# A decoder block on eight cores: Q and V projections of the next head group issued inside the attention loop of the current one

## The chip, the cores and the metric

The kernel runs on all 8 cores of one Trainium2 chip. Each core takes half of one batch entry (2048 of its 4096 positions) and runs the same program on its own data; the cores exchange nothing. The metric is the device time of the slowest core in microseconds (us). TensorE (PE) does the matmuls, VectorE (DVE) and ScalarE (ACT) empty PSUM and do elementwise work, GpSimd (POOL) does a little elementwise work on SBUF, SyncE (SP) issues the DMAs. An engine runs its own instructions in the order in which the program wrote them and waits on semaphores of the others.

## The reference, cut to what matters

One layer with two token mixers. Branch A is attention in three head groups of eight heads of width 64, with (window, dilation) = (128, 1), (512, 4), (2048, 16): a query attends to 129 keys that lie `dilation` positions apart. Branch B is a gated recurrence and is not touched by the change.

```
proj = x @ w_in + b_in          # columns: q, k, v of 3 groups, gates, recurrence inputs
q, k = rope(q), rope(k)         # rotary embedding, 64 wide
for g, (window, dilation) in ((128,1), (512,4), (2048,16)):
    o_g, lse_g = softmax attention over [previous block, current block] of 128 keys,
                 positions regrouped by residue mod dilation
attn = sum_g softmax(lse)_g * o_g ;  y_a = (attn * silu(g_attn)) @ w_attn_proj
out = layer_norm(alpha * x + (gate_a * y_a + gate_b * y_b) @ w_out + b_out)
```

## The kernel before, in words

Three stages stand behind one another with a barrier between them: attention, the recurrence, and the output products with the layer norm. The change touches the first alone (about 79 to 872 us of the trace).

Four **pairs** of heads are handled in turn, and in each pair the three groups, so there are twelve iterations; I call them by their dilation d = 1, 4, 16. Before the first group of a pair stands the SiLU gate ("gate", 4 tiles, lines 380 to 391). An iteration then has these parts, in this order on every engine:

- **K** (396 to 415): a tile is 8 matmuls of 512 columns into one of the two PSUM banks pA0, pA1 (`inproj`, line 294), a ScalarE copy with bias (360), a GpSimd multiply by the cosine table (362), a permuting matmul into the one bank pB (366), a VectorE multiply by the sine table (368) and a VectorE add into the key buffer (371). There are 4 tiles for the core's own positions and a halo tile (128 columns for d = 1, 512 for d = 4) or 4 more tiles (d = 16). The matmul of line 366 and what follows it (together the **rope** of a tile) are put off by one tile: `defer` stores them and the next `inproj` runs them through `flush`.
- **Q** (416 to 422): 4 tiles of the same kind; the last add is two adds of 64 partitions each.
- **V** (423 to 452): 4 tiles plus a halo tile, or 8; only a ScalarE copy follows (429).
- **Transposes** (455 to 468): groups of four 128 by 128 transposes into the one bank pT and a VectorE copy (441); 5 groups, 8 for d = 16.
- **Attention** (471 to 541): 16 steps. `emit_S` issues scores (492, 493) into a ring of four banks, pS0, pS1, pA0, pA1, each followed by a ScalarE exp (495), two key tiles ahead; `emit_XY` issues 8 small matmuls (519, 520) that sum values (X) and denominators (Y). After every fourth step VectorE moves X and Y into two accumulators: copies for d = 1 (529), adds for d = 4 and 16 (531). X and Y alternate between two sets of banks, (pX, pY) and (pB, pT).

After d = 16 the pair is finished on VectorE by a reciprocal of 2048 columns, a multiply and a scaled multiply (543 to 545). Weights come through `load_w`: it takes the next entry of the list WORDER, and issues the DMA and the ScalarE cast (220) of the weights two entries on. Three weight buffers and two staging buffers rotate.

## Time and profile before

| | us |
|---|---|
| median of 3 runs | 1620.68 (1619.4 to 1622.49) |
| the profiled execution, its own time | 1623.28 |
| span of its slowest core (core 6) | 1621.8 |
| spans of the eight cores | 1605.0 to 1621.8 |
| granted TensorE clock of the cores, mean | 0.902 to 0.908 |
| TensorE busy | 1195.0 (74%) |
| VectorE busy | 958.4 (59%) |
| ScalarE busy | 751.7 (46%) |

The busy shares are means over three different stages. A granted clock of 1.00 means 2.4 GHz and of 0.50 means 1.2 GHz. In the rows below, a timeline row names the start, the busy time, the engine, the line, what is written and read, a count, and in brackets how long the engine had been idle and what ended that.

### The profile page before, as it was taken

What the parts mean: (1) busy time and instruction counts of PE and PEld (TensorE: products, weight loads), DVE (VectorE), ACT (ScalarE), POOL (GpSimd) and SP (SyncE); (2) the same over time, 40 slices, a digit from 0 to 9 for tenths busy, and PEclk for the clock granted to TensorE, in tenths of its full rate; (3) what the DMA queues carried; (4) which work ended last, traced back from release to release, by engine and by line L of the source; (5) the groups of instructions that cost most, each with busy time, mean ns of one, the idle gap of its engine ahead of it and who ended that gap; (6) DMA issues with size and microseconds to landing.
All of it is one profiled execution on the core that took longest, in us unless ns stands there. A gap on an engine that the chain in (4) does not pass through costs nothing.

```text
span 1621.8 us, 23271 instructions; the slowest of 8 cores (1605.0 to 1621.8 us)
## 1 busy us (share of the span) xinstructions
PE 1195.0 (74%) x7067; PEld 566.5 (35%) x7156; DVE 958.4 (59%) x1171; ACT 751.7 (46%) x1343; POOL 244.3 (15%) x184
## 2 busy tenths in 40 slices
PE   0179875898758897588984888888882899992553
PEld 0034433444434354243451333333330344440221
DVE  0256556565465664746736788888884233331887
ACT  2244434444344343343441888888893332322321
POOL 1122110222102220012300000000000000001776
PEclk9699987899878998799987999999996899996887
DMA  8921000110001100001001000000004201105342
GB/s 244 292 96 40 14 27 14 40 40 15 26 14 40 40 27 14 27 27 40 14 2 52 27 26 26 15 27 27 27 1 154 80 29 51 40 1 189 135 143 91
DMA packets 24168, 90.53 MB, mean 56 GB/s; under 512 B 2672, under 2 KB 2800, under 8 KB 23536
## 3 DMA queue, kind: packets, MB, share of 16 engines
q1 hardware_dynamic: 24048, 89.05, 17.3%
q8 instruction: 61, 1.00, 0.3%
q14 instruction: 59, 0.48, 0.1%
HBM read 80.65 MB, written 8.39 MB: 55 GB/s over the span
## 4 chain that ended last, share of the span: by engine, by line
PE 45%; DVE 27%; issue 10%; DMA 8%; ACT 7%; POOL 2%; DVEq 1%; SPq 0%; POOLq 0%; ACTq 0%
PE pA L294 20%; DVE s_arena L371 9%; DVE s_arena L368 4%; PE pY L809 4%; DVE s_arena L543 3%; DMA s_wst<-win 2%; PE pS L492 2%; DMA s_wst<-xT 2%; PE pT L438 2%; PE pA L492 2%; PE pX L294 2%; PE pX L801 2%; DVE s_arena L441 2%; PE pS L493 2%; PE pA L493 2%
## 5 line engine op out<-in xcount | busy, mean ns | idle before, releaser
L294 PE MATMUL pA<-s_XT,s_wbf 128*128 128x512 bf16 (+1 forms) x2503 | 590.5, 384 | 165.3 <-ACT s_arena L387 86.0
L294 PEld LDWEIGHTS pA<-s_XT,s_wbf 128*128 128x128 bf16 x2560 | 249.9, 99 | 460.1 <-issue 194.4
L362 POOL TENSOR_TENSOR s_arena<-s_arena 128x512 f32<-128x512 bf16 (+1 forms) x120 | 136.9, 1141 | 602.7 <-ACT s_arena L360 485.3
L371 DVE TENSOR_TENSOR s_arena<-s_arena 64x512 bf16<-64x512 f32 (+1 forms) x168 | 197.5, 1176 | 17.5
L360 ACT ACTIVATE s_arena<-pA,s_cst 128x512 bf16<-128x512 f32 (+1 forms) x120 | 81.1, 676 | 151.7 <-PE pA L294 143.0
L495 ACT ACTIVATE s_arena<-pS 128x128 bf16<-128x128 f32 (+1 forms) x280 | 76.1, 316 | 112.0 <-PE pS L493 108.0
L876 PE MATMUL pA<-s_arena 128*128 128x512 bf16 x250 | 73.1, 453 | 70.6 <-DVE s_arena L880 43.4
L368 DVE TENSOR_TENSOR s_arena<-pB,s_arena 128x512 f32<-128x512 f32 (+1 forms) x120 | 81.4, 678 | 39.0 <-PE pB L366 27.4
L441 DVE COPY s_arena<-pT 128x512 bf16<-128x512 bf16 (+1 forms) x72 | 29.8, 413 | 109.4 <-PE pT L438 108.1
L429 ACT ACTIVATE s_arena<-pA,s_cst 128x512 bf16<-128x512 f32 (+1 forms) x72 | 48.2, 670 | 93.6 <-PE pA L294 93.2
L495 ACT ACTIVATE s_arena<-pA 128x128 bf16<-128x128 f32 (+1 forms) x272 | 75.5, 324 | 14.7 <-PE pA L493 11.3
L813 DVE SCALAR_TENSOR_TENSOR s_arena<-s_arena,pX 128x512 f32<-128x512 f32 x32 | 22.0, 688 | 100.9 <-ACT s_arena L795 73.1
L220 ACT ACTIVATE s_wbf<-s_wst 128x1024 bf16<-128x1024 f32 x72 | 74.9, 1049 | 9.9 <-DMA s_wst<-win 9.9
L438 PE MATMUL pT<-s_CB,s_arena 128*128 128x128 bf16 x276 | 35.0, 261 | 55.8 <-DVE s_arena L441 43.9
L366 PE MATMUL pB<-s_arena,s_CB 128*128 128x512 bf16 (+1 forms) x120 | 44.7, 372 | 39.6 <-DVE s_arena L368 32.9
L845 POOL TENSOR_TENSOR s_XT<-s_XT 128x1024 f32<-128x1024 f32 x16 | 37.7, 2360 | 236.6 <-ACT s_XT L844 236.6
L791 ACT ACTIVATE s_arena<-pA,s_cst 128x512 f32<-128x512 f32 x32 | 22.0, 687 | 104.4 <-PE pA L294 104.4
L221 POOL CAST s_arena<-s_arena 128x1024 bf16<-128x1024 f32 x2 | 2.1, 1040 | 442.5 <-DMA s_wst<-wlp 439.2
L876 PEld LDWEIGHTS pA<-s_arena 128*128 128x128 bf16 x256 | 27.8, 113 | 115.8 <-issue 100.0
L653 ACT ACTIVATE s_arena<-pB,s_cst 128x512 f32<-128x512 f32 x64 | 44.0, 688 | 52.1 <-PE pB L649 46.7
L703 DVE TENSOR_TENSOR_SCAN s_arena<-s_arena 128x512 f32<-128x512 f32 x48 | 61.6, 1284 | 5.0
L492 PE MATMUL pA<-s_arena 128*128 128x128 bf16 (+1 forms) x272 | 63.7, 265 | 0.2
(128 smaller groups left out, 2132.6 us busy)
## 6 DMA issues: line engine op xcount, KB each, us to landing
s_wst<-win SPq DMA_DIRECT2D x72, 512.0 KB, 3.6
s_AG<-xT SPq DMA_DIRECT2D x23, 512.0 KB, 9.5
s_XT<-xres SPq DMA_DIRECT2D x16, 512.0 KB, 3.7
y<-s_XT SPq DMA_DIRECT2D x16, 512.0 KB, 2.6
s_wst<-xT SPq DMA_DIRECT2D x9, 512.0 KB, 9.2
s_arena<-tab SPq DMA_DIRECT2D x4, 1024.0 KB, 16.2
s_wst<-wo SPq DMA_DIRECT2D x8, 512.0 KB, 4.1
s_arena<-wlp SPq DMA_DIRECT2D x6, 512.0 KB, 7.3
```

The source lines that it names most:

```text
L220: return lambda e: e.activation(out=dst_ap, in_=src_ap, func=AF.Identity)
L294: ins = e.matmul(pst[:, 0:n], lhsT=w[:, kc * 128:(kc + 1) * 128], rhs=movfn(kc), start=(kc == 0), stop=(kc == 7))
L360: T.op('act', lambda e: e.activation(out=knb[:, 0:n], in_=pst[:, 0:n], func=AF.Identity, bias=col(bcol), scale=1.0), [psres] + CST, ['kn%d ...
L362: T.op('pool', lambda e: e.tensor_tensor(out=t1b[:, 0:n], in0=knb[:, 0:n], in1=ctab, op=ALU.mult), ['kn%d' % i] + TAB, ['t1%d' % i])
L368: T.op('dve', lambda e: e.tensor_tensor(out=t2[:, 0:n], in0=pB[:, 0:n], in1=stab, op=ALU.mult), ['pB'] + TAB, ['t2'])
L371: T.op('dve', lambda e, d_=d_, lo=lo, hi=hi: e.tensor_tensor(out=d_, in0=srcview(t1b[lo:hi, 0:n], d), in1=srcview(t2[lo:hi, 0:n], d), op=A ...
L438: ins = e.transpose(out=pT[:, 128 * q:128 * q + 128], in_=sv, identity=ident)
L492: e.matmul(pst, lhsT=KT[:, kcol:kcol + 128], rhs=QTP[hh][:, q0:q0 + ncols], start=True, stop=False)
L493: return e.matmul(pst, lhsT=ident, rhs=msk, start=False, stop=True)
L495: T.op('act', lambda e, pst=pst, ptb=ptb, ncols=ncols: e.activation(out=ptb[:, 0:ncols], in_=pst, func=AF.Exp, scale=0.125), [psres], [ptres])
L809: ins = e.matmul(pY[:, 0:512], lhsT=WLP[:, 1024 * kc + 128 * dc:1024 * kc + 128 * dc + 128], rhs=HGv[:, kc, sl], start=(kc == 0), stop=(kc ...
L876: ins = e.matmul(pst[:, 0:512], lhsT=MGv[:, kc, 128 * tt:128 * tt + 128], rhs=WO[:, 1024 * kc + 512 * hf:1024 * kc + 512 * hf + 512], star ...
```

## The change

Q and V of the next iteration are issued in the attention loop of the current one. The list `extra` holds the next iteration's V tiles (5, or 8 for d = 16) and then its 4 Q tiles, and one of them is issued behind `emit_XY` of each step until the list is empty. What follows from this is part of the change too: the query buffers are doubled (QTPS), while the value buffer stays single; in the loop all projection tiles use the bank pA0 alone; the scores rotate over three banks (pS0, pS1, pA1); X and Y keep one set (pX, pY), since pB serves the Q ropes. The rope of the last Q tile is flushed behind the loop. K, the gate and the transposes stay ahead of the loop, and V and Q of the very first iteration stand ahead of everything. WORDER follows the new order.

```diff
-        for pair_ in range(4):
-            WORDER.append(36 + pair_)
-            for g_ in range(3):
-                WORDER += [12 + 4 * g_ + pair_, 4 * g_ + pair_, 24 + 4 * g_ + pair_]
+        WORDER += [24 + 4 * its_[0][1] + its_[0][0], 4 * its_[0][1] + its_[0][0]]
+        for i_, (p_, g_) in enumerate(its_):
+            if g_ == 0:
+                WORDER.append(36 + p_)
+            WORDER.append(12 + 4 * g_ + p_)
+            if i_ + 1 < len(its_):
+                pn_, gn_ = its_[i_ + 1]
+                WORDER += [24 + 4 * gn_ + pn_, 4 * gn_ + pn_]
...
         def next_pA():
+            if pa_only0[0]:
+                return pA[0], 'pA0'
...
+        SB3 = [(pS[0], 'bS0'), (pS[1], 'bS1'), (pA[1], 'pA1')]
+        XY1 = ((pX, 'pX'), (pY, 'pY'))
...
-                        pst = SBANKS[si][0][:, 0:ncols]
+                    pst = SB3[si][0][:, 0:ncols]
...
-                    (bx, bxres), (by, byres) = XYSETS[(gb // 4) % 2]
+                (bx, bxres), (by, byres) = XY1
...
+            pa_only0[0] = True
+            extra = list(extra)
+            for s in range(d):
+                for b in range(nb):
+                    need = min(tidx[(s, b)] + LOOK, len(tiles) - 1)
+                    while emitted[0] <= need:
+                        emit_S(emitted[0])
+                        emitted[0] += 1
+                    emit_XY(s, b)
+                    if extra:
+                        extra.pop(0)()
+            while extra:
+                extra.pop(0)()
+            flush()
+            pa_only0[0] = False
...
+        for f_ in v_tiles(0) + q_tiles(0):
+            f_()
+        flush()
+        for it in range(NI):
+            pair, g = iters[it]
+            if g == 0:
+                gattn(pair)
+            k_phase(it)
+            flush()
+            v_transposes(it)
+            extra = (v_tiles(it + 1) + q_tiles(it + 1)) if it + 1 < NI else []
+            attention(it, extra)
+            if g == 2:
+                finalize(pair)
```

The bodies of `k_phase`, `q_tiles`, `v_tiles`, `v_transposes`, `gattn` and `finalize` are the old code, moved into functions.

On TensorE, in the first attention loop (d = 1), where the eighth step ends and the ninth begins, the program before has the last sums into pB and pT, the scores that are two key tiles ahead, and sums into the other set:

```order
L520 MATMUL pT<-s_arena,s_CB 64x128
L492 MATMUL pA0<-s_arena 128x256
L493 MATMUL pA0<-s_CB 128x256
L492 MATMUL pA1<-s_arena 128x256
L493 MATMUL pA1<-s_CB 128x256
L519 MATMUL pX<-s_arena 64x128
```

At the same place the changed program has the sums into pY, the third Q tile of the next iteration, a rope matmul, the scores, and sums into pX again:

```order
L568 MATMUL pY<-s_arena,s_CB 64x128
L303 MATMUL pA0<-s_XT,s_wbf2 128x512 x8
L376 MATMUL pB<-s_arena,s_CB 128x512
L540 MATMUL pS0<-s_arena 128x256
L541 MATMUL pS0<-s_CB 128x256
L540 MATMUL pS1<-s_arena 128x256
L541 MATMUL pS1<-s_CB 128x256
L567 MATMUL pX<-s_arena 64x128
```

The projection and its rope matmul have come between two steps, and the sums behind them go to the bank that VectorE has to empty first.

On VectorE, from the last moves of the first loop into K of the second iteration (d = 4), the program before has the two moves and then the K ropes:

```order
L529 COPY s_arena<-pB 128x512
L529 COPY s_arena<-pT 128x512
L368 TENSOR_TENSOR s_arena<-pB,s_arena 128x512
L371 TENSOR_TENSOR s_arena<-s_arena 128x4x128
L368 TENSOR_TENSOR s_arena<-pB,s_arena 128x512
L371 TENSOR_TENSOR s_arena<-s_arena 128x4x128
```

The changed program has, from a little further ahead, two Q ropes, the moves after the twelfth and the sixteenth step, the last Q rope, and the first K rope:

```order
L378 TENSOR_TENSOR s_arena<-pB,s_arena 128x512
L381 TENSOR_TENSOR s_arena<-s_arena 64x4x128 x2
L378 TENSOR_TENSOR s_arena<-pB,s_arena 128x512
L381 TENSOR_TENSOR s_arena<-s_arena 64x4x128 x2
L577 COPY s_arena<-pX 128x512
L577 COPY s_arena<-pY 128x512
L577 COPY s_arena<-pX 128x512
L577 COPY s_arena<-pY 128x512
L378 TENSOR_TENSOR s_arena<-pB,s_arena 128x512
L381 TENSOR_TENSOR s_arena<-s_arena 64x4x128 x2
L378 TENSOR_TENSOR s_arena<-pB,s_arena 128x512
L381 TENSOR_TENSOR s_arena<-s_arena 128x4x128
```

Q ropes now stand between the moves, and one of them stands between the last moves and K.

## Rows read from the trace of the kernel before

**Rows 1.** The page, part 1: busy us, share and count of each engine.
```profile
PE 1195.0 (74%) x7067; PEld 566.5 (35%) x7156; DVE 958.4 (59%) x1171; ACT 751.7 (46%) x1343; POOL 244.3 (15%) x184
```
**Rows 2.** Windows, core 6: stretch, length, busy (count) per engine, PEclk, DMA share, GB/s.
```profile
119.70:136.40 16.70, 16.52 (x197) 10.74 (x198) 4.09 (x7) 11.97 (x35) 0.00 (x0) 0.84 0.01 2
136.40:172.90 36.50, 28.95 (x139) 12.52 (x141) 26.14 (x28) 11.75 (x17) 10.48 (x9) 1.00 0.15 44
172.90:188.80 15.90, 15.71 (x211) 11.04 (x211) 6.74 (x7) 12.26 (x41) 0.00 (x0) 0.90 0.01 3
188.80:241.80 53.00, 43.13 (x203) 19.25 (x206) 33.83 (x37) 15.84 (x23) 13.96 (x12) 0.93 0.09 30
241.80:258.90 17.10, 16.58 (x256) 12.36 (x256) 6.39 (x7) 13.71 (x65) 0.00 (x0) 0.92 0.01 3
258.90:317.30 58.40, 34.66 (x170) 15.51 (x172) 41.68 (x35) 17.02 (x26) 9.73 (x9) 0.84 0.12 36
317.30:334.00 16.70, 16.54 (x196) 10.58 (x195) 4.09 (x7) 11.94 (x35) 0.00 (x0) 0.83 0.01 2
```
**Rows 3.** Timeline of VectorE, ropes: Q (d = 1), K and Q (d = 4), K (d = 16).
```profile
110.57 1.48 DVE L371 TENSOR_TENSOR s_arena<-s_arena 64x512 bf16<-64x512 f32 x2
...
148.45 1.36 DVE L371 TENSOR_TENSOR s_arena<-s_arena 128x512 bf16<-128x512 f32 x1
149.91 0.69 DVE L368 TENSOR_TENSOR s_arena<-pB,s_arena 128x512 f32<-128x512 f32 x1
...
156.39 2.51 DVE L371 TENSOR_TENSOR s_arena<-s_arena 64x512 bf16<-64x512 f32 x2
...
163.23 2.25 DVE L371 TENSOR_TENSOR s_arena<-s_arena 64x512 bf16<-64x512 f32 x2
...
200.71 1.31 DVE L371 TENSOR_TENSOR s_arena<-s_arena 128x512 bf16<-128x512 f32 x1
```
**Rows 4.** Timeline of VectorE, moves of X and Y: d = 1, then d = 4.
```profile
134.17 0.69 DVE L529 COPY s_arena<-pX 128x512 f32<-128x512 f32 x1 [2.30 <-PE pY L520]
134.78 0.68 DVE L529 COPY s_arena<-pY 128x512 f32<-128x512 f32 x1
...
188.81 1.09 DVE L531 TENSOR_TENSOR s_arena<-s_arena,pB 128x512 f32<-128x512 f32 x1 [0.60 <-PE pT L520]
189.81 1.08 DVE L531 TENSOR_TENSOR s_arena<-s_arena,pT 128x512 f32<-128x512 f32 x1
```
**Rows 5.** Timeline of VectorE, copies of the transposes: d = 4, d = 16.
```profile
169.74 0.42 DVE L441 COPY s_arena<-pT 128x512 bf16<-128x512 bf16 x1 [0.71 <-PE pT L438]
...
240.58 0.42 DVE L441 COPY s_arena<-pT 128x512 bf16<-128x512 bf16 x1 [0.94 <-PE pT L438]
```
**Rows 6.** Timeline of VectorE, second pair: first gate tile, first and last K rope.
```profile
279.13 0.69 DVE L389 SCALAR_TENSOR_TENSOR s_arena<-s_arena 128x512 bf16<-128x512 f32 x1
...
288.95 0.69 DVE L368 TENSOR_TENSOR s_arena<-pB,s_arena 128x512 f32<-128x512 f32 x1 [1.72 <-PE pB L366]
...
297.48 0.29 DVE L371 TENSOR_TENSOR s_arena<-s_arena 128x128 bf16<-128x128 f32 x1
```
**Rows 7.** Chain of waits: three V tiles in a row (start us, us, what).
```profile
108.35 5.19 PE pA L294 x24
```
**Rows 8.** Timeline of TensorE: a Q rope matmul (d = 4).
```profile
156.43 0.38 PE L366 MATMUL pB<-s_arena,s_CB 128*128 128x512 bf16 x1 [1.31 <-DVE s_arena L368]
```
**Rows 9.** Timeline of ScalarE: the exps of one step (d = 1).
```profile
128.17 0.66 ACT L495 ACTIVATE s_arena<-pS 128x256 bf16<-128x256 f32 x2 [0.24 <-PE pS L493]
```
**Rows 10.** Chain of waits: the start of the stage.
```profile
68.86 20.21 DMA s_wst<-win
...
91.69 0.69 DVE s_arena L368
```
**Rows 11.** Windows, columns as in rows 2: start of an attention; K to Q.
```profile
119.70:125.00 5.30, 5.30 (x38) 3.39 (x38) 0.23 (x1) 3.56 (x10) 0.00 (x0) 0.51 0.01 3
152.00:160.00 8.00, 5.21 (x23) 1.94 (x22) 7.17 (x9) 3.01 (x4) 3.28 (x3) 1.00 0.24 65
```

More of the change, by code:

```diff
@@ L333, in build @@
         accY = cv.f32(2048)
-        QTP = [cv.bf16(2048) for _ in range(2)]
+        QTPS = [[cv.bf16(2048) for _ in range(2)] for _ in range(2)]
         KT = cv.bf16(4096)
@@ L377, in build, with gattn @@
         xhalo = lambda kc: XTv[:, kc, 0:2048]
-        for pair in range(4):
+        iters = [(pair_, g_) for pair_ in range(4) for g_ in range(3)]
+        NI = len(iters)
+        SB3 = [(pS[0], 'bS0'), (pS[1], 'bS1'), (pA[1], 'pA1')]
+        XY1 = ((pX, 'pX'), (pY, 'pY'))
+        def gattn(pair):
             c = 36 + pair
@@ L416, in build @@
-                c = 4 * g + pair
-                w, wres = load_w(c)
-                for j in range(4):
-                    pst, psres = next_pA()
-                    inproj(w, wres, pst, psres, lambda kc, j=j: xmain(kc)[:, 512 * j:512 * j + 512], 512, xcols=(2048 + 512 * j, 2560 + 512 * j))
-                    rope_tile(pst, psres, 512, C_BIN + c, tabs[0][:, 512 * j:512 * j + 512], tabs[1][:, 512 * j:512 * j + 512],
-                              [(dstview(QTP[0][0:64, :], d, j), 0, 64), (dstview(QTP[1][64:128, :], d, j), 64, 128)], 'QT', d)
@@ new lines, in q_tiles, with mk, f @@
+        def q_tiles(it):
+            pair, g = iters[it]
+            d = DILS[g]
+            c = 4 * g + pair
+            qs = QTPS[it % 2]
+            qres = 'QT%d' % (it % 2)
+            st_ = {}
+            def mk(j):
+                def f():
+                    if 'w' not in st_:
+                        st_['w'] = load_w(c)
+                    w, wres = st_['w']
+                    pst, psres = next_pA()
+                    inproj(w, wres, pst, psres, lambda kc: xmain(kc)[:, 512 * j:512 * j + 512], 512, xcols=(2048 + 512 * j, 2560 + 512 * j))
+                    rope_tile(pst, psres, 512, C_BIN + c, tabs[0][:, 512 * j:512 * j + 512], tabs[1][:, 512 * j:512 * j + 512],
+                              [(dstview(qs[0][0:64, :], d, j), 0, 64), (dstview(qs[1][64:128, :], d, j), 64, 128)], qres, d)
+                return f
+            return [mk(j) for j in range(4)]
@@ L429, in vproj, with v_tiles, mk, f @@
+        def v_tiles(it):
+            pair, g = iters[it]
+            d = DILS[g]
+            nhalo = {1: 128, 4: 512, 16: 2048}[d]
+            c = 24 + 4 * g + pair
+            st_ = {}
+            def mk(movfn, n, col0, xc):
+                def f():
+                    if 'w' not in st_:
+                        st_['w'] = load_w(c)
+                    w, wres = st_['w']
+                    pst, psres = next_pA()
+                    inproj(w, wres, pst, psres, movfn, n, xcols=xc)
                     T.op('act', lambda e: e.activation(out=VTN[:, col0:col0 + n], in_=pst[:, 0:n], func=AF.Identity,
@@ L534, in build @@
-                LOOK = 2
-                for s in range(d):
-                    for b in range(nb):
-                        need = min(tidx[(s, b)] + LOOK, len(tiles) - 1)
-                        while emitted[0] <= need:
-                            emit_S(emitted[0])
-                            emitted[0] += 1
-                        emit_XY(s, b)
+                return f
+            fs = [mk((lambda kc, j=j: xmain(kc)[:, 512 * j:512 * j + 512]), 512, 2048 + 512 * j, (2048 + 512 * j, 2560 + 512 * j))
+                  for j in range(4)]
```

253 lines of the change are left out of this document (131 added, 122 removed).

## The prediction

> **What bounds the kernel now.** I read the page's busy shares first [rows 1]: TensorE is busy for 74% of the span, no other engine over 60%. That is a mean over three stages, so next I cut the attention stage into windows, at the ends of the attention loops and at their first scores [rows 2]. I call the stretch from the end of one loop to the first scores of the next **stage A** of the iteration, and the loop **stage B**. The loops are full of TensorE: 16.52 of 16.70 us for d = 1, 15.71 of 15.90 for d = 4, 16.58 of 17.10 for d = 16. ScalarE is busy there for 12 to 14 us, and in a step it does 0.66 us of exps and then waits 0.24 for TensorE [rows 9]. So a step costs TensorE's 0.90 us, about half for scores and half for sums, and there is almost nothing in a loop into which a projection could be laid for free. TensorE's idle time is in stage A: 7.6 of 36.5 us for d = 4, 9.9 of 53.0 for d = 16, 23.7 of 58.4 for d = 1 (where the pair is finished on VectorE). What it waits for there is VectorE. A projection tile costs TensorE 5.19 / 3 = 1.73 us [rows 7], 1.95 with its rope matmul, which is as long as one of the eight, 0.22. A rope costs VectorE 0.69 + 1.36 and two gaps of 0.1 = 2.25 us for K of d = 4, 2.20 for d = 16, and for Q of d = 4 0.69 + 2.51 + 0.2 = 3.40 [rows 3]: the rope matmul waits 1.31 us for VectorE [rows 8]. But the V tiles, which need no VectorE, stand behind Q and hide VectorE's remaining backlog. The question is therefore not whether projections fit into the loop, but what VectorE's queue looks like when they are there and when V no longer stands behind the ropes.
>
> **What moves.** Into a loop go, at TensorE's price: for d = 1 (next is d = 4) 5 V and 4 Q tiles, 9 × 1.73 + 3 × 0.22 = 16.2 us; for d = 4, 8 V and 4 Q, 21.4; for d = 16, 4 V, a short halo of 0.45 and 4 Q, 15.0. Together 52.6 per pair. As the loop is TensorE's, all of it adds to stage B. I take nothing off; the most that could come off is the idle time of rows 2, 0.9 us per pair. ScalarE gets a copy of 0.7 us in a step that grows from 0.90 to 2.6, so it stays hidden, and so does the cast, and the weight's DMA, whose buffers rotate as before. The copy must free pA0 before the next projection; between two projections TensorE has 0.90 us of scores and sums, the copy with its hand-over about as much, so I count nothing. The ring of three score banks instead of four costs nothing as long as ScalarE waits for TensorE [rows 9].
>
> **The sums wait for VectorE.** X and Y have one set of banks. After steps 4, 8 and 12 the next sums wait until VectorE has emptied both: 0.69 + 0.68 less overlap, 1.3 us for copies, 2.1 for adds [rows 4], with hand-over 1.5 and 2.3. Meanwhile TensorE has one projection (1.73) and 0.45 of scores, 2.18, when the list is not yet empty. So after step 4 there is 0 to 0.1 us of stall. But a Q rope is in VectorE's queue ahead of the later moves. Without GpSimd beside it that rope takes 0.69 + 2.25 + 0.2 = 3.1 us for d = 4 and 16, and 0.69 + 1.48 + 0.2 = 2.4 for d = 1 [rows 3]. For d = 1 I count from the end of the seventh step, where the first Q rope begins: it ends at 3.2, the move at 4.5, the sums may start at 4.6; TensorE is there at 0.9 + 1.73 + 0.22 + 0.45 = 3.3, a stall of 1.3. The second and third ropes are done at 7.6 and 10.7, the move after step 12 at 12.0; TensorE wants it at 10.15, a stall of 1.95. Together 3.25. The same count for d = 4, where Q begins at step 9, gives 0.1 + 0.1 + 2.35 = 2.55, and for d = 16 0.1 + 1.4 + 1.85 = 3.35. The very last loop has no projections: 3 × (2.3 − 0.45) = 5.55. Over the kernel: 3 × 9.15 + 3.25 + 2.55 + 5.55 = 38.8 us of stall that did not exist.
>
> Stage B of a pair thus grows by 52.6 + 9.15 = 61.7 us, four pairs 246.8, less 15.0 + 3.35 − 5.55 = 12.8 for the last loop: **+234.0**.
>
> **Stage A.** Now there are the last move, the last Q rope, K, and the transposes, all on VectorE one behind the other. For d = 4: copies until 1.4, the rope 3.1, five K ropes of 2.25 = 11.25, then the transposes. These used to wait for ScalarE's V copy; now their first VectorE copy stands behind the last K rope. A group takes 0.42 + 0.71 = 1.13 us [rows 5]; from the end of the ropes to the first scores it is 0.1 + 0.42 + 3 × 1.13 and about 0.5 for TensorE's last group = 4.4. Sum 20.2, against 36.5: −16.3. For d = 16: adds until 2.1, rope 3.1, eight ropes of 2.20 = 17.6, eight groups at 0.42 + 0.94 = 1.36, by the same count 9.2: 32.0 against 53.0: −21.0. For d = 1, three times: the first gate tile comes 279.13 − 258.9 = 20.2 us after the loop [rows 6]. The last Q rope of 2.4 stands ahead of the reciprocal and is not hidden by anything, since TensorE, ScalarE and VectorE all wait for this chain: 22.6. From there to the first K rope 9.8, K ropes 8.8 [rows 6], transposes 4.4: 45.6 against 58.4, −12.8. Sum: 3 × 12.8 + 4 × 37.3 = **−187.6**.
>
> So 52.6 us of TensorE work leave stage A per pair, but stage A shrinks by only 50.1: VectorE, not TensorE, is its length, and what hid VectorE's backlog has gone.
>
> **The start.** ScalarE's cast of the fourth weight waits for a DMA until 89.1, and the first rope runs at 91.7 [rows 10]. That stays: behind it are now four Q ropes (2.4 each, and 2.51 − 2.25 = 0.26 more with GpSimd beside them [rows 3], 10.6 in all), the gate 9.8, K 8.8, transposes 4.4, so the first scores are at 91.7 + 33.6 = 125.3 instead of 119.7: **+6**, between 0 (if gate and ropes overlap) and 8.
>
> **Sum.** 6 + 234.0 − 187.6 = +52.4. The profiled execution took 1623.3, 2.6 above the median of the runs, so the sum says 1675.7 for it and 1673 for the median. The stages behind the barrier do not change.
>
> **Where it is uncertain.** No row shows a rope between moves, or one set of banks; the stalls are 0 if VectorE were always done in time, and at most the full move at every one of the 36 boundaries, 12 × 1.5 + 24 × 2.3 = 73, if nothing covered them. I take 38.8, since the queue is strict and each duration has a row. On this the Trainium skill has a rule, in Perfetto Trace Analysis, section Optimizing Tensor Performance: independent matmul groups should rotate through PSUM banks, so that emptying one overlaps the matmuls of the next. In the rows of before the moves do lie beside the other set's sums, with no TensorE idle time. By the rule alone the loss of the rotation would cost the 73 us, and the time would be 1707; the projection behind the sums covers part of it, which is why my sum is lower.
>
> **Rivals.**
>
> Faster: VectorE keeps up, and no queue of its own delays anything. Then there is no stall (−38.8), and stage A goes at TensorE's pace: for d = 4 5 × 1.95 + 0.9 + 2.25 + 4.5 = 17.4 instead of 20.2, for d = 16 27.9 instead of 32.0, for d = 1 without the 2.4 us rope. That is 4 × 6.9 + 7.2 = 35 us more, and 1673 − 38.8 − 35 = 1599. It decides from the point where a Q rope plus a move takes less than the 2.8 us of a step with a Q tile; they take 4.4 and 5.2. For it speaks only that VectorE is busy for 4 to 7 us of a loop; the queue's order speaks against it. Chance 0.08.
>
> No stalls, but the backlog in stage A as I count it: 1673 − 39 = 1634, still slower. It needs ropes that finish before the moves are due. Chance 0.13.
>
> The clock: at the start of a loop it is at 0.51, 1.2 GHz, after the transposes, in which TensorE idled between groups [rows 11]. If each of the about 19 later stalls of 1.3 to 2.4 us brings it down for 3 to 5.3 us, each costs 1.5 to 2.6 us: 28 to 50 more, about 1712. Against it: TensorE idled for 2.8 of the 8 us from 152 to 160, once 1.31 us on end, and kept 1.00 [rows 8, 11]. The skill, in TensorE: Matmul & The Clock Gate, Part 1, says that the throttled state is the default and that activity releases it; whether stalls of this size suffice no run here shows. Chance 0.09.
>
> Nothing covers a move, because the projection itself is held up (its bank pA0 is freed late, behind exps, so that it starts when the move ends): 1673 + 73 − 39 = 1707. Chance 0.05.
>
> That the change does not do what it says is excluded by the order.
>
> **How the numbers follow.** My forecast has 0.65, its own range 1655 to 1695 (stalls by a half either way). The range of 8 in 10 takes in the rival without stalls at 1634 and reaches up to part of the two above: 1630 to 1704. About 0.2 % (3 us) is what a measurement tells from no change. Faster: 0.08. Same: 0.03, from between the first two rivals. Slower: 0.89.
>
> **What would show it.** In the changed profile the loops of d = 1, 4, 16 should be about 36, 40 and 35 us long, with TensorE waiting for the move (its line 577 or 579) 1 to 2.5 us after steps 8 and 12; stage A about 20 and 32 us for d = 4 and 16; a Q rope right behind the last move and ahead of the reciprocal; the wait of the gate 2.4 us longer. Stage A at 17 and 28 us would mean that VectorE has no backlog; loops at 33, 37 and 32 that the stalls are absent; a granted clock under 0.9 in the later part of a loop would be the third rival. Each of these would make the sum wrong by the amounts above.

## The result, and the profile after

The changed kernel takes 1761.45 us (1759.14 the fastest run), the kernel before took 1622.73 beside it: ratio 1.086 [1.085, 1.087], slower. The forecast was 1673 with a range of 1630 to 1704; the direction was right, the size was not: about +50 was forecast, +139 came. The profiled execution of the changed kernel took 1759.72, its slowest core's span is 1758.1 (core 2). Some executions were disturbed on one die and are left out of every ratio; four of the kernels below (four score banks, two projection banks, Q alone, transposes over two banks) had so many that their undisturbed runs are given and not their median.

The page of the changed kernel, busy time per engine and the granted clock in 40 slices (answers to [rows 1]):

```profile
PE 1245.8 (71%) x7156; PEld 581.2 (33%) x7156; DVE 963.1 (55%) x1173; ACT 747.8 (43%) x1343; POOL 244.9 (14%) x184
...
PEclk9689889688987989887997589999999599997886
```

VectorE, ScalarE and GpSimd do the same work as before. TensorE does the same work too, but is busy 51 us longer, while its mean granted clock is 0.87 against 0.90, and 85 us of further idle time stand beside it. With the moved work counted as in the prediction, 29 of the 51 us lie in the attention loops (10 of them in the last), 17 in stage A and 5 behind the barrier.

Windows of the changed kernel, columns as in [rows 2]: stage A and loop of d = 1, of d = 4, of d = 16, and the very last loop, which carries no projections:

```profile
311.10:358.00 46.90, 22.65 (x97) 9.53 (x97) 33.76 (x26) 9.31 (x15) 5.07 (x5) 0.68 0.08 23
358.00:396.90 38.90, 33.03 (x273) 17.50 (x272) 14.21 (x16) 19.11 (x46) 4.63 (x4) 0.94 0.09 28
396.90:418.80 21.90, 14.21 (x67) 6.36 (x67) 16.34 (x19) 3.61 (x6) 5.81 (x5) 0.81 0.07 25
418.80:464.20 45.40, 38.79 (x310) 20.44 (x309) 15.16 (x16) 21.26 (x55) 4.65 (x4) 0.95 0.07 24
464.20:497.20 33.00, 21.91 (x106) 9.83 (x106) 24.86 (x29) 5.84 (x9) 9.30 (x8) 0.81 0.05 17
497.20:542.30 45.10, 35.21 (x334) 20.09 (x333) 14.47 (x16) 22.11 (x76) 4.65 (x4) 0.92 0.08 25
957.90:990.80 32.90, 27.60 (x259) 17.70 (x257) 6.34 (x7) 15.65 (x64) 0.00 (x0) 0.50 0.00 1
```

Cut in the same way over the whole stage (means over the pairs), against the forecast:

| us | before | forecast | after | after − forecast, over the kernel |
|---|---|---|---|---|
| first scores at | 119.7 | 125.3 | 126.0 | 0.7 |
| stage A, d = 4 (4 times) | 36.9 | 20.2 | 21.8 | 6.5 |
| stage A, d = 16 (4) | 52.9 | 32.0 | 33.3 | 5 |
| stage A, d = 1 (3) | 58.3 | 45.6 | 46.1 | 1.5 |
| loop, d = 1 (4) | 16.3 | 36.15 | 39.1 | 11.7 |
| loop, d = 4 (4) | 16.0 | 39.85 | 45.4 | 22.3 |
| loop, d = 16 (3) | 17.2 | 35.45 | 45.2 | 29.1 |
| the last loop | 17.8 | 22.65 | 32.8 | 10.1 |

The sum is 87, the difference of the profiled executions 1759.7 − 1675.7 = 84. Stage A came out nearly as worked out; 73 of the 87 us are in the loops.

What TensorE waits for (waits of the whole program: engine, bank, line, what it waits for; total us, times, longest):

```profile
PE pT L490 <- DVE s_arena L493: 65.4, 60, 3.1
...
PE pA L303 <- ACT s_arena L467: 43.5, 42, 32.0
...
PE pS L540 <- ACT s_arena L543: 19.7, 34, 0.9
PE pX L567 <- DVE s_arena L577: 18.9, 8, 2.4
PE pX L567 <- DVE s_arena L579: 18.2, 13, 2.5
...
PE pA L540 <- ACT s_arena L543: 11.1, 19, 0.8
...
PE pA L303 <- ACT s_arena L370: 3.2, 12, 0.4
```

The waits for the moves (567 for 577 and 579) are 18.9 + 18.2 = 37.1 us; the forecast had 38.8. The sum agrees, its parts do not: a loop of d = 1 waits 4.7 us where 3.25 was counted, one of d = 4 2.4 (2.55), one of d = 16 1.8 (3.35), the last 3.05 (5.55). Scores (540) wait 19.7 + 11.1 = 30.8 us for exps, 24 of them in the three loops of d = 16 and none in the last loop. Projections (303) wait 43.5 − 32.0 = 11.5 us in 41 places for ScalarE's V copy (467; the one of 32.0 stands before the first loop) and 3.2 us for its copy of a Q tile (370), 14 us inside the loops. Both had been put at nothing.

**The ring of three.** TensorE at the start of the first d = 16 loop, in steps with a V tile (start, us; in brackets the idle time before and what ended it):

```profile
272.89 1.90 PE L303 MATMUL pA<-s_XT,s_wbf 128*128 128x512 bf16 x8
...
275.94 0.22 PE L540 MATMUL pS<-s_arena 128*128 128x128 bf16 x1 [0.82 <-ACT s_arena L543]
...
276.50 1.90 PE L303 MATMUL pA<-s_XT,s_wbf 128*128 128x512 bf16 x8
```

and ScalarE beside it:

```profile
274.94 0.69 ACT L467 ACTIVATE s_arena<-pA,s_cst 128x512 bf16<-128x512 f32 x1 [1.97 <-PE pS L541]
275.53 0.44 ACT L543 ACTIVATE s_arena<-pS 128x128 bf16<-128x128 f32 x2
```

A step of d = 16 has four score tiles and the ring three banks, so the fourth score needs the exp of the first of the same step, and that exp stands in ScalarE's queue behind the copy of the projection. The period is 276.50 − 272.89 = 3.61 us where 1.73 + 1.07 = 2.8 was counted.

**The single projection bank.** TensorE in the first loop (d = 1), two successive V tiles:

```profile
132.63 1.89 PE L303 MATMUL pA<-s_XT,s_wbf 128*128 128x512 bf16 x8
...
135.50 1.89 PE L303 MATMUL pA<-s_XT,s_wbf 128*128 128x512 bf16 x8 [0.19 <-ACT s_arena L467]
```

ScalarE's copy of the first of them:

```profile
134.67 0.69 ACT L467 ACTIVATE s_arena<-pA,s_cst 128x512 bf16<-128x512 f32 x1 [1.64 <-PE pA L303]
```

The period is 2.87 us: 2.04 from the projection's start until ScalarE begins, 0.69 of copy, 0.14 until TensorE goes on. The forecast had 1.73 + 0.90 = 2.63.

**The moves.** VectorE and TensorE where the first Q ropes meet the moves of the first loop:

```profile
150.00 3.27 DVE L381 TENSOR_TENSOR s_arena<-s_arena 64x512 bf16<-64x512 f32 x2
153.30 0.69 DVE L577 COPY s_arena<-pX 128x512 f32<-128x512 f32 x1
153.91 0.68 DVE L577 COPY s_arena<-pY 128x512 f32<-128x512 f32 x1
```

```profile
154.73 0.26 PE L567 MATMUL pX<-s_arena 128*64 128x128 bf16 x2 [2.33 <-DVE s_arena L577]
...
162.87 0.26 PE L567 MATMUL pX<-s_arena 128*64 128x128 bf16 x2 [2.39 <-DVE s_arena L577]
```

This is the queue that the prediction describes: the move behind the Q rope, the sums behind the move. The stalls are 2.33 and 2.39 where 1.3 and 1.95 were counted. The pair of adds ahead of the first takes 3.27 us and that ahead of the second 2.83, where 2.25 was counted; in both a GpSimd multiply of 1.16 us runs beside them (from 149.98 and from 158.15), and the pair between them, with none beside it, takes 2.25.

### The profile page after: what moved, and what is told of

Read it like the earlier page. It is cut to its first block, busy times and chain, and to the rows that moved or that the text cites. A ratio compares the mean times of both kernels' runs of the same rounds, so it can differ in the third digit from the quotient of the medians.

```text
span 1758.1 us, 22932 instructions; the slowest of 8 cores (1747.1 to 1758.1 us)
## 1 busy us (share of the span) xinstructions
PE 1245.8 (71%) x7156; PEld 581.2 (33%) x7156; DVE 963.1 (55%) x1173; ACT 747.8 (43%) x1343; POOL 244.9 (14%) x184
## 4 chain that ended last, share of the span: by engine, by line
PE 42%; DVE 26%; issue 13%; ACT 9%; DMA 7%; POOL 1%; DVEq 1%; SPq 0%; ACTq 0%; POOLq 0%
PE pA L303 22%; DVE s_arena L381 8%; DVE s_arena L378 4%; PE pY L881 3%; DVE s_arena L600 3%; DMA s_wst<-xT 2%; DMA s_wst<-win 2%; PE pT L490 2%; ACT s_arena L467 2%; PE pS L540 2%; PE pX L303 2%; PE pX L873 2%; DVE s_arena L579 2%; DVE s_arena L493 1%; PE pX L567 1%
## 5 line engine op out<-in xcount | busy, mean ns | idle before, releaser
L303 PE MATMUL pA<-s_XT,s_wbf 128*128 128x512 bf16 (+1 forms) x2560 | 619.0, 390 | 179.1 <-ACT s_wbf L220 64.5
L381 DVE TENSOR_TENSOR s_arena<-s_arena 64x512 bf16<-64x512 f32 (+2 forms) x168 | 200.1, 1191 | 17.9 <-DVE s_arena L378 0.5
L543 ACT ACTIVATE s_arena<-pS 128x128 bf16<-128x128 f32 (+1 forms) x372 | 109.1, 318 | 159.1 <-PE pS L541 154.7
L579 DVE TENSOR_TENSOR s_arena<-s_arena,pX 128x512 f32<-128x512 f32 x32 | 34.2, 1070 | 175.2 <-PE pY L568 174.9
L948 PE MATMUL pA<-s_arena 128*128 128x512 bf16 x256 | 78.9, 478 | 67.1 <-DVE s_arena L952 40.5
L540 PE MATMUL pS<-s_arena 128*128 128x128 bf16 (+1 forms) x372 | 91.8, 269 | 22.0 <-ACT s_arena L543 19.7
L541 PE MATMUL pS<-s_CB 128*128 128x128 bf16 (+1 forms) x372 | 93.4, 274 | 0.0
L490 PE MATMUL pT<-s_CB,s_arena 128*128 128x128 bf16 x276 | 40.3, 294 | 65.4 <-DVE s_arena L493 65.4
L220 ACT ACTIVATE s_wbf<-s_wst 128x1024 bf16<-128x1024 f32 x72 | 75.0, 1050 | 11.7 <-DMA s_wst<-win 11.7
L567 PE MATMUL pX<-s_arena 128*64 128x128 bf16 x384 | 52.1, 255 | 37.5 <-DVE s_arena L577 18.9
L376 PE MATMUL pB<-s_arena,s_CB 128*128 128x512 bf16 (+1 forms) x120 | 47.5, 396 | 39.0 <-DVE s_arena L378 31.3
L543 ACT ACTIVATE s_arena<-pA 128x256 bf16<-128x256 f32 (+1 forms) x180 | 57.6, 320 | 37.7 <-PE pA L541 22.1
```

What stands on the lines that cost most here:

```text
L220: return lambda e: e.activation(out=dst_ap, in_=src_ap, func=AF.Identity)
L303: ins = e.matmul(pst[:, 0:n], lhsT=w[:, kc * 128:(kc + 1) * 128], rhs=movfn(kc), start=(kc == 0), stop=(kc == 7))
L381: T.op('dve', lambda e, d_=d_, lo=lo, hi=hi: e.tensor_tensor(out=d_, in0=srcview(t1b[lo:hi, 0:n], d), in1=srcview(t2[lo:hi, 0:n], d), op=A ...
L490: ins = e.transpose(out=pT[:, 128 * q:128 * q + 128], in_=sv, identity=ident)
L540: e.matmul(pst, lhsT=KT[:, kcol:kcol + 128], rhs=qs[hh][:, q0:q0 + ncols], start=True, stop=False)
L541: return e.matmul(pst, lhsT=ident, rhs=msk, start=False, stop=True)
```

## The experiments

All ratios are to the kernel before on the same chip (its medians there were 1617 to 1618), with 95% intervals; lengths of loops are those of the slowest core's trace. Differences to the changed kernel are taken between ratios, in us of 1618. Where the order of the projections changes, the weight list follows. "..." in a diff stands for lines left out.

### The banks alone, with nothing moved

**Three score banks in the kernel before.**

```diff
-        SBANKS = [(pS[0], 'bS0'), (pS[1], 'bS1'), (pA[0], 'pA0'), (pA[1], 'pA1')]
+        SBANKS = [(pS[0], 'bS0'), (pS[1], 'bS1'), (pA[1], 'pA1')]
...
-                        si = (2 * i + hh) % 4
+                        si = (2 * i + hh) % 3
```

> The kernel before with its scores on three banks (pS0, pS1, pA1), nothing else. Theory A: d = 16 loops lose 16 x 0.45 = 7 us each at full clock, the others under 1: 1622 + 28 = 1650; if the gaps keep the clock at 1.2 GHz, as in the last loop of the changed kernel, the loop grows from 17.3 to about 30 and the time is 1675. Rivals B and C: no change, 1622.

Measured 1665.99, ratio 1.029 [1.028, 1.031]: +48, between theory A's two values; both rivals, which had no change, are out. Loops 15.8, 18.1 and 29.5, 25.5, 29.5, 25.8 (d = 1, 4, 16). The first d = 16 loop:

```profile
237.80:267.30 29.50, 27.30 (x259) 17.58 (x258) 6.37 (x7) 16.43 (x65) 0.00 (x0) 0.50 0.00 1
```

TensorE's work, 16.6 us before, fills 27.3: the loop ran at 1.2 GHz from end to end. The ring does not cost only its waits, it costs the clock. The wait itself is small at this clock. The fourth score of a step starts 0.46 us behind the matmul ahead of it, where its neighbours stand 0.11 apart, so it is held back by 0.35 us; in the loop the profile lists no wait of TensorE, as the ends of its matmuls cover this one:

```profile
250.45 0.31 PE L493 MATMUL pS<-s_CB 128*128 128x128 bf16 x1
250.91 0.27 PE L492 MATMUL pS<-s_arena 128*128 128x128 bf16 x1
```

**One set of banks for X and Y in the kernel before.**

```diff
-                    (bx, bxres), (by, byres) = XYSETS[(gb // 4) % 2]
+                    (bx, bxres), (by, byres) = XYSETS[0]
```

> The kernel before with X and Y always in (pX, pY), nothing else. The prediction's price for this: a loop of d = 1 loses 3 x (1.5 - 0.45) = 3.2 us, one of d = 4 or 16 3 x (2.3 - 0.45) = 5.6, sum over 12 loops 58: 1680. Theory A agrees with that. Rival B says that it costs much more than that, some 80 to 100, since the missing part of the prediction has to come from here: 1710. Rival C: as theory A.

Measured 1678.12, ratio 1.037 [1.035, 1.039]: +60, as expected in total. Loops 20.1, 20.3 and 24.0 to 27.1. The extra is 3.7 us for d = 1 (3.2 counted), 4.3 for d = 4 (5.6) and 8.4 for d = 16 (5.6); the first d = 16 loop has 0.71 as its granted clock:

```profile
247.80:274.50 26.70, 21.50 (x259) 16.21 (x258) 6.52 (x7) 14.38 (x65) 0.00 (x0) 0.71 0.01 2
```

On this core the clock falls three times inside the loop, each time about when TensorE waits for a move, and comes back in between. The first of these waits, and the clock behind it:

```profile
256.46 0.31 PE L519 MATMUL pX<-s_arena 128*64 128x128 bf16 x2 [1.57 <-DVE s_arena L531]
```

```profile
256.60:259.80 3.20, 3.20 (x38) 2.47 (x37) 0.00 (x0) 1.60 (x8) 0.00 (x0) 0.50 0.03 5
260.00:263.30 3.30, 1.74 (x28) 1.19 (x24) 2.06 (x2) 1.60 (x9) 0.00 (x0) 1.00 0.00 0
```

This is the prediction's clock rival at work, in a loop without projections.

**Both.** (The two edits together.)

> The kernel before with both restrictions at once (three score banks, X and Y always in pX and pY); no projection is moved. Alone they cost 48 and 60 us. Theory A: they add up, since the one stalls scores and the other sums; about 1617 + 108 = 1725. Rival: in the loops of d = 16 both bring the same half clock, which can be lost only once (four loops at 25 to 29 us with either restriction against 17): then those loops are about 31 and not 36, and the time is about 1617 + 108 - 20 = 1705 or less. Either way the rest up to the changed kernel's 1756 is what the moved projections themselves cost net.

Measured 1708.79, ratio 1.056 [1.054, 1.059]: +91, not 108. The d = 16 loops are 32.8, 31.5, 32.3 and 31.3 us, the first of them at 0.50 throughout, as the last loop of the changed kernel:

```profile
246.80:279.60 32.80, 27.49 (x258) 17.65 (x258) 6.42 (x7) 16.43 (x65) 0.00 (x0) 0.50 0.01 2
```

The rival was nearer, in the total and in the loops. 91 of the 139 us can thus be had without moving one projection. (In the changed kernel the split is another: its loops with projections are back at 1.00 some 3 to 5 us after their start.)

### One mend at a time in the changed kernel

**Four score banks**, the fourth being pT, free in the loop. This kernel is the base of several below.

```diff
-        SB3 = [(pS[0], 'bS0'), (pS[1], 'bS1'), (pA[1], 'pA1')]
+        SB3 = [(pS[0], 'bS0'), (pS[1], 'bS1'), (pA[1], 'pA1'), (pT32, 'pT')]
...
-                    si = (2 * i + hh) % 3
+                    si = (2 * i + hh) % 4
```

> The changed kernel with the scores on four banks again (pS0, pS1, pA1, pT; pT is idle in the loop). Theory A: what the prediction missed is the ring of three. In a step with four score tiles the fourth waits for the exp of the first, which stands on ScalarE behind the projection's copy: about 1.0 us in a step with a projection, 0.45 without. With four banks a d = 16 loop goes from 45.1 to about 34 us, a d = 4 loop from 45.4 to about 41, a d = 1 loop stays at 39, the last loop goes from 32.8 to 22 with its clock back at 0.9: 3 x 11 + 4 x 4 + 11 = 60 us, 1701. Rival B: it is the single set of X and Y banks, then nothing moves, 1755 or more. Rival C: it is the single projection bank, then nothing moves either.

Its runs took 1727.9, 1728.6 and 1740.1, ratio 1.070 [1.066, 1.074]: −25 (19 to 32; −29 by the two quicker runs), half of what was expected or less. Loops 38.9, 44.7, 39.5 (d = 16, from 45.2), last 27.2; the profiled run is the longest of the three, and these means leave out the third pair of its slowest core, whose loops of d = 1 and 4 took 43.6 and 47.8 us at 0.74 and 0.79. The waits of scores for exps are nearly gone from its list (0.4 us). In a loop of d = 16 7.9 us of them went, but the waits for moves grew from 1.8 to 4.2 us, since TensorE reaches the sums earlier without its waits for exps, and the projections wait 0.7 us for pA0. Its V tiles there now start 2.87 us apart, the period of the single projection bank:

```profile
269.89 1.89 PE L303 MATMUL pA<-s_XT,s_wbf 128*128 128x512 bf16 x8
...
272.76 1.89 PE L303 MATMUL pA<-s_XT,s_wbf 128*128 128x512 bf16 x8 [0.18 <-ACT s_arena L467]
```

**Two projection banks** (pA0 and pA1 in turn, the ring of three is pS0, pS1, pT).

```diff
-        SB3 = [(pS[0], 'bS0'), (pS[1], 'bS1'), (pA[1], 'pA1')]
+        SB3 = [(pS[0], 'bS0'), (pS[1], 'bS1'), (pT32, 'pT')]
...
-            pa_only0[0] = True
```

> The changed kernel with projections in the loop alternating over pA0 and pA1, and the scores still on three banks (pS0, pS1, pT). Rival C: the wait of a projection for the copy out of pA0 was the missing part, then the time falls by 40 or more, to 1715 or below. Theory A: only the waits that the trace shows as projection behind copy go, 7 x 0.2 in a d = 1 loop and some 3 to 4 in a d = 4 loop, 14 us in all (1745); the wait of the fourth score tile stays, since the copy still stands ahead of the exp on ScalarE, so d = 16 loops stay at 45.

Ratio 1.081 [1.078, 1.083], about 1748: −9 (5 to 13) against the changed kernel, where −14 was expected. In the first loop the projections now start 2.63 us apart, the forecast's step:

```profile
130.81 1.90 PE L303 MATMUL pA<-s_XT,s_wbf 128*128 128x512 bf16 x8
133.44 1.90 PE L303 MATMUL pA<-s_XT,s_wbf 128*128 128x512 bf16 x8
```

The loops of d = 4 gain 2.2 us. Those of d = 1 gain nothing (39.2): their waits for the copy are gone, but the granted clock is 0.89 and not 0.94. Those of d = 16 are 0.9 longer (46.1); there the ring binds.

**The last loop with the banks of before.**

```diff
-                    si = (2 * i + hh) % 3
...
+                    RS = SB3 if it + 1 < NI else SBANKS
+                    si = (2 * i + hh) % len(RS)
...
-                (bx, bxres), (by, byres) = XY1
+                (bx, bxres), (by, byres) = XY1 if it + 1 < NI else XYSETS[(gb // 4) % 2]
```

> The changed kernel, but its last loop, which has no projections to carry, uses the banks as before (four score banks, two sets of X and Y). Theory A: that loop's 32.8 us at a clock of 0.50 come from waits for moves and for score banks, and it returns to 17.8; 15 us off, about 1742 where the changed kernel has 1757 (ratio to before 1.077). Rival: the low clock comes from the transposes ahead of it and stays; then the loop is at about 27 to 30 and the time 1752.

Measured 1743.14, ratio 1.078 [1.076, 1.080]: −13, and the last loop is 17.8 us:

```profile
956.70:974.60 17.90, 17.50 (x259) 13.09 (x256) 6.46 (x7) 13.05 (x64) 0.00 (x0) 0.86 0.01 2
```

It still begins at half clock, behind the same transposes (its first scores take 0.31 us and not 0.22), but comes back. That the clock stayed low in that loop was thus due to its banks; that it began low was not.

### Which projections are moved

**Q ahead of V in the loop** (on the kernel with four score banks), so that VectorE has its Q ropes behind it when the loop ends.

```diff
-            extra = (v_tiles(it + 1) + q_tiles(it + 1)) if it + 1 < NI else []
+            extra = (q_tiles(it + 1) + v_tiles(it + 1)) if it + 1 < NI else []
```

> The run with four score banks (1731) and, in the loop, the next Q tiles ahead of the V tiles instead of behind them. Theory A (VectorE's queue order): the last Q rope is done long before the loop ends, so stage A is shorter by its 3.1 us for d = 4 and 16 and by 2.4 us ahead of each reciprocal, 8 x 3.1 + 3 x 2.4 = 32 us; the moves after steps 8 and 12 no longer have a rope ahead of them, only the one after step 4 has, so of the stalls one remains of two for d = 1 and 16: another 10 to 15. About 1686. Rival D (the backlog of VectorE is not what sets stage A): under 10 us, 1722.

Measured 1699.13, ratio 1.051 [1.049, 1.053]: −32 against four banks alone (−28 against their two quicker runs), where −45 was expected. Stage A is 20.3, 31.1 and 43.0. Ahead of the reciprocal 3.0 us are gone (2.4 expected), but for d = 4 and 16 only 1.4 of the 3.1: VectorE is done with the Q ropes, yet waits 2.42 us for the first K rope. The reciprocal now follows the last move directly:

```profile
300.33 1.01 DVE L579 TENSOR_TENSOR s_arena<-s_arena,pY 128x512 f32<-128x512 f32 x1
301.44 12.95 DVE L600 RECIPROCAL s_arena<-s_arena 128x2048 f32<-128x2048 f32 x1
```

In the changed kernel the last Q rope stands between the last move, which ends at 313.3, and the reciprocal:

```profile
313.20 0.70 DVE L378 TENSOR_TENSOR s_arena<-pB,s_arena 128x512 f32<-128x512 f32 x1
314.01 1.48 DVE L381 TENSOR_TENSOR s_arena<-s_arena 64x512 bf16<-64x512 f32 x2
315.52 12.95 DVE L600 RECIPROCAL s_arena<-s_arena 128x2048 f32<-128x2048 f32 x1
```

**V alone in the loop**, Q behind K as before (four score banks).

```diff
-            extra = (v_tiles(it + 1) + q_tiles(it + 1)) if it + 1 < NI else []
+            extra = v_tiles(it + 1) if it + 1 < NI else []
...
-        for f_ in v_tiles(0) + q_tiles(0):
+        for f_ in v_tiles(0):
...
             k_phase(it)
+            for f_ in q_tiles(it):
+                f_()
             flush()
```

> Four score banks, and only the next V tiles in the loop; Q stays between K and the transposes. Theory A: V hid VectorE's rope backlog and the start of the transposes. Without it stage A is K and Q at VectorE's pace: 33 us for d = 4 (36.7 before), 44 for d = 16 (53), 54.5 for d = 1 (58.2), a gain of 16 per pair, while 30 us of V go into the loops with 6 of waits for pA0 and 8 of stalls for the moves: +28 per pair, 1618 + 105 = 1720. Rival D: TensorE's time is conserved, a stage A shrinks by what leaves it, and only stalls and waits are paid: +14 per pair, 1675.

Measured 1748.48, ratio 1.082 [1.079, 1.083], worse than moving both. Stage A is 34.1, 44.6 and 55.5 us (33, 44 and 54.5 expected): taking 5 × 1.73 = 8.65 us of TensorE work out of stage A of d = 4 shortens it by 36.9 − 34.1 = 2.8. In that stage VectorE works without a listed wait from 159.3 to 185.0, and TensorE waits 5.38 us for it between the first two groups of transposes. This bears out the prediction's main step: V had been hiding VectorE's ropes. It hid them in part: for d = 16 8.3 us are saved of 8 × 1.73 = 13.8, for d = 1 2.8 of 7.4. The total is 28 above expectation. The loops (28.5, 34.0, 31.4) are not the reason: per pair they are 44 us longer, as expected. Stage A saves 13.8 us per pair and not 16, and nothing ahead of the very first pair; the first scores come 7.8 us later, and the last loop, which has no projections, takes 25.3 instead of 17.8.

**Q alone in the loop**, in four steps of sixteen, each rope flushed early; V stays behind K (four score banks).

```diff
-            extra = (v_tiles(it + 1) + q_tiles(it + 1)) if it + 1 < NI else []
+            extra = q_tiles(it + 1) if it + 1 < NI else []
...
-                    if extra:
+                    n = s * nb + b
+                    if extra and n in (0, 3, 7, 11):
                         extra.pop(0)()
+                    if n in (1, 5, 9, 13):
+                        flush()
```

> Four score banks, and only the next Q tiles in the loop, behind steps 1, 4, 8 and 12, so that three of them stand behind a move, each rope issued two steps later; V stays between K and the transposes. Theory A: 7.6 us go into a loop, a projection covers each move (2.18 of 2.3), no two projections are near each other, so stalls and waits are 1 to 3 us; stage A loses 4 Q ropes that VectorE had behind K and keeps V as cover: -11 for d = 4 and 16, -8 for d = 1. Net -1 to -3 per iteration: 1618 - 25 = 1593, between 1580 and 1610. Rival D: 7.6 us leave, 7.6 come in, stalls on top: 1630.

There is one undisturbed run, 1648.38 beside 1617.24, and so no interval: +31 where a gain was expected. Its stage A is 25.9, 41.6 and 50.4: per pair 36.9 + 52.9 + 58.3 − 117.9 = 30.2 us saved, as expected, with 4 × 1.95 = 7.8 of TensorE work moved per iteration, more than the work itself, because the ropes leave with it. But the loops are 27.4, 28.1 and 27.8 us, 10.6 to 12.1 longer; above 7.8 of work that is 2.8 to 4.4 us, of which 2.2 to 4.2 are waits, most of them at the three moves (0.84, 0.75 and 0.75 in the first loop):

```profile
135.71 0.26 PE L567 MATMUL pX<-s_arena 128*64 128x128 bf16 x2 [0.84 <-DVE s_arena L577]
```

Stage A gives 30.2 and the loops take 33.9 per pair; the last loop is 26.7 and not 17.8, and the start 3.5 later.

### The transposes and the clock

**Transposes over two banks in the kernel before** (pT and pX in turn; pX is free there).

```diff
-                            ins = e.transpose(out=pT[:, 128 * q:128 * q + 128], in_=sv, identity=ident)
+                            ins = e.transpose(out=tb[:, 128 * q:128 * q + 128], in_=sv, identity=ident)
```

(tb, tres = TB2[tcount[0] % 2] is taken per group, with TB2 = [(pT, 'pT'), (pX[:].bitcast(BF16), 'pX')], and the copy reads tb.)

> The kernel before with its transposes alternating over two banks, pT and pX, nothing else. A group then takes the longer of VectorE's 0.42 + gap and TensorE's 0.22 to 0.4 instead of both one after the other (1.13 to 1.36): 4 x 0.6 for d = 1 and 4, 7 x 0.8 for d = 16, 42 us over the twelve iterations, 1576. If the clock, which falls in the transposes, falls later or not at all, up to 20 more. Rival D says nothing here; if the copies were VectorE's own bound, nothing moves.

Ratio 0.968 [0.966, 0.970], runs of 1563.0 to 1565.6: **−52, faster than both kernels**. Windows of its first loop and of stage A of d = 4:

```profile
114.60:129.00 14.40, 14.37 (x198) 9.31 (x198) 4.39 (x8) 11.06 (x35) 0.00 (x0) 1.00 0.01 3
129.00:163.20 34.20, 28.88 (x141) 12.38 (x141) 25.92 (x28) 11.84 (x17) 10.46 (x9) 1.00 0.15 47
```

Against [rows 2], stage A of d = 4 is 2.3 us shorter and the loop of d = 1, in which nothing was edited, another 2.3: it starts at 1.00 and not at 0.51 [rows 11]. This is the rule of the Trainium skill that the prediction quoted (Perfetto Trace Analysis, Optimizing Tensor Performance: rotate independent matmul groups through PSUM banks). The change took such a rotation from the sums; the transposes had never had one. Here the rule and the runs agree both ways, +60 and −52.

**Three score banks, with the transposes over two banks** (in the kernel before, the two edits shown above together).

> The kernel before with three score banks, as in the run that cost 48 us, but the transposes ahead of each loop over two banks, which alone gave -52 us. What is asked: why did the d = 16 loops with three score banks run at 1.2 GHz to their end? Theory A: a loop that starts at half clock, behind the gaps between the transposes, is kept there by its own waits for exps of 0.4 us a step, but those waits can't bring the clock down by themselves. Then the d = 16 loops now stay at 1.00 and last 16 x 1.42 = 22.7 instead of 29.5 or 25.5; the whole is 1565 + 4 x 2.3 for d = 4 + 4 x 6.3 = 1599. Rival: the waits bring the clock down wherever it starts; then the loops of d = 16 stay at 25 to 29 us with a clock of 0.5 to 0.8, and the whole is 1565 + 9 + 4 x 11 = 1618.

Measured 1614.55, ratio 0.997 [0.996, 0.999]: the ring of three costs about +48 again, and by the total the rival is nearer. The trace says more than either. All 32 loops of d = 16 (four on each of eight cores) begin at half clock; it falls up to 2.9 us ahead of their first score, during the transposes, and so ahead of the ring's first wait. On core 1 it is soon at full clock and stays there although the waits for exps go on:

```profile
224.70:227.00 2.30, 2.12 (x19) 1.31 (x17) 0.67 (x2) 1.41 (x6) 0.00 (x0) 0.50 0.00 0
...
230.70:248.40 17.70, 13.81 (x201) 9.24 (x200) 6.03 (x6) 11.42 (x50) 0.00 (x0) 1.00 0.01 2
```

on core 2 it comes back late, and on core 4 not at all:

```profile
232.70:247.70 15.00, 13.88 (x133) 9.06 (x132) 3.84 (x4) 7.84 (x32) 0.00 (x0) 0.50 0.01 1
247.70:256.70 9.00, 7.07 (x104) 4.73 (x101) 2.10 (x3) 5.96 (x25) 0.00 (x0) 0.98 0.01 3
```

```profile
227.00:256.50 29.50, 27.32 (x260) 17.61 (x257) 6.57 (x8) 16.40 (x65) 0.00 (x0) 0.50 0.01 1
```

The loop takes 23.6, 27.1 and 29.5 us on these cores (theory A's 22.7 for one at full clock). Of the 32 loops 24 come to 1.00, between 2.7 and 18.5 us after their first score, and none of them loses it again, although each step has its wait for an exp (0.3 us at full clock); the other eight stay at 0.50 to their end. So the waits of the ring of three do not bring the clock down here, they keep it from coming back. What stays open is why all 32 loops begin low: with four score banks and the same transposes over two banks only 13 of 32 did, and those were back within 4.2 us. The Trainium skill (TensorE: Matmul & The Clock Gate, A second HAM failure mode: psum-queue depth-cycling) names small idle times between groups of matmuls that cycle through PSUM banks as a cause of a clock that goes up and down. Here the run with one set of banks for X and Y swings like that; the runs with a ring of three show the idle times and the cost, but a loop that stays low.

**All mends in the changed kernel**: four score banks, Q first, transposes over two banks, the last loop with the old banks (the four diffs above).

> The changed kernel with all mends: four score banks, next Q ahead of next V, transposes over two banks, the last loop with the banks of before. From 1699 (four banks and Q first): last loop 23.8 to 17.8, -6; transposes over two banks gave 52 us in the kernel before (2.3 to 5.3 us of stage A and about 2 us at the start of the loops of d = 1 and 4); here the same, as VectorE's copies stand behind the same ropes, perhaps less for the loops: -40 to -52. Theory A: 1645. Rival: the first copies wait for VectorE's K ropes anyway, so that only the groups' gaps go: -25, 1668. In both it stays behind the kernel before.

Measured 1639.96, ratio 1.013 [1.011, 1.015], 5 below theory A and far from its rival. Stage A and loop of d = 4, second pair (d = 16: 26.2 and 36.7 us):

```profile
365.90:383.60 17.70, 12.28 (x67) 5.82 (x67) 13.54 (x16) 3.82 (x6) 5.80 (x5) 0.86 0.10 31
383.60:426.40 42.80, 37.50 (x311) 20.74 (x310) 18.75 (x19) 20.50 (x55) 5.55 (x4) 0.98 0.09 26
```

−118 us against the changed kernel, and still 22 above the kernel before and about 74 above the kernel before with the same mend of the transposes. So the move of V and Q is a loss here even with these mends. Two restrictions stay in every loop that carries projections, the single projection bank and the single set of X and Y; no run moves V and Q without them.

## Why the prediction was right in direction and wrong in size

- **"The question is not whether projections fit into the loop, but what VectorE's queue looks like": right.** Stage A came to 21.8, 33.3 and 46.1 where 20.2, 32.0 and 45.6 were worked out, and V alone in the loop saved 2.8 us of 8.65. The last Q rope stands ahead of the reciprocal as described.
- **"As the loop is TensorE's, all of it adds to stage B": right.** No run showed a loop that grew by less than the work put into it.
- **The waits for moves, 38.8 us: right in kind, and in sum by luck**, 37.1 in the trace. The stalls were 0.4 to 1.0 longer in the d = 1 loop, for the reason shown above, and shorter in the others; in those of d = 16 the waits for exps gave VectorE time, and with four score banks they are 4.2 us and not 1.8. The run with one set of banks in the unmoved program came out at +60 where 4 × (3.2 + 5.6 + 5.6) = 58 was worked out, and that is partly luck too: 3.7 and 4.3 in the loops of d = 1 and 4, and 8.4 in those of d = 16, where the clock is part of it.
- **"The ring of three score banks costs nothing as long as ScalarE waits for TensorE": wrong, and the costliest step.** It was argued from ScalarE's busy time in a step with two score tiles [rows 9]. In a d = 16 step there are four, so the fourth depends on the first exp of its own step. The runs showed 30.8 us of waits in the changed kernel, −25 when mended, and +48 in the unmoved program.
- **"The copy must free pA0 ... so I count nothing": wrong, term mis-sized.** 2.87 us a step instead of 2.63, 14 us of waits in the loops; −9 when a second bank is given. The "about as much" of the prediction compared 0.90 with the copy alone; the way from the projection's last matmul to ScalarE's start and back to TensorE is part of the period.
- **The last loop, 22.65: wrong.** It took 32.8 us, since it has the narrow banks and no projections and ran at half clock from end to end; 15 us of it are gone with the old banks. Its waits for moves were 3.05 us and not 5.55; what the sum left out is the clock.
- **The clock rival: right that the clock matters, wrong in place.** In the changed kernel's loops with projections it is 0.92 to 0.95, low at their start and again at their end, so the 28 to 50 us forecast for them did not come, though those of d = 1 and 4 have stalls of 2.3 to 2.5 us. Without projections such stalls do bring it down, as the run with one set of banks shows. In the changed kernel the clock's price lies in the last loop (about 10 us), in some of the 19 us of busy time named below, and for a small part in the transposes, which run at 0.50 behind a wait of 3.13 us: 1.33 us a group instead of 1.13 for d = 4.
- **Stage A, 13 us above the forecast.** For d = 16 the time from the last K rope to the first scores was 9.1 us as worked out, for d = 4 4.9 instead of 4.4. The larger part, 1.2 to 1.3 us in each stage of d = 4 and 16, lies ahead of that. For d = 16 the last Q rope began 0.8 us later than counted and its adds took 3.13 us instead of 2.25; for d = 4 VectorE waited 0.89 us for the first K rope, whose add took 2.08 us instead of 1.36.

TensorE behind its longest wait in stage A of d = 4, and the clock there (answer to [rows 5]):

```profile
182.38 0.59 PE L490 MATMUL pT<-s_CB,s_arena 128*128 128x128 bf16 x4 [3.13 <-DVE s_arena L493]
```

```profile
181.50:186.80 5.30, 2.18 (x17) 1.50 (x18) 2.01 (x5) 0.00 (x0) 0.00 (x0) 0.50 0.00 0
```

Of the 87 us of the table the trace accounts for 30.8 (ring) + 14 (projection bank) + 10.1 (last loop) + 13 (stage A) = 68. The rest is TensorE's busy time in the loops with projections: 33.2, 38.7 and 35.1 us for d = 1, 4 and 16, where work of 32.7, 37.1 and 31.6 was counted, 19 us over eleven loops. The half clock at their start and end is in it, but no run separates it from the rest. Nor does any run tell whether the ring's clock cost in the unmoved program could be had back with anything other than a fourth bank.

## What to carry to other kernels

When a change takes a bank from a ring, write out one period of the chain that the bank closes (matmul, hand-over, copy, hand-over, next matmul) and count the tiles of the busiest step against the ring; a comparison of mean busy times says nothing on either. Before work is moved out of a stage, ask what it hides there: Q took its ropes along and saved more than its own time, V alone saved about a third of its own for d = 1 and 4 and 60% for d = 16. And look at what stands ahead of a dense stretch: small gaps there cost twice, once themselves and once in the clock of what follows.
